# Splitting each gemm tile of a two-layer decoder trunk into a sweep over rounded weights and a sweep over low weights

### What is the reference?

```python
D_MODEL, SEQ, DEC_BATCH, DEPTH, P_DIM, RET_HEADS, CONV_CH = 2048, 256, 8, 2, 256, 8, 1024
for i in range(DEPTH):
    hn = _rms_norm(x, g_pre[i])
    z = hn @ w_in[i]                          # 2048 x 7168, float32
    q, k, v, g_r, a, b, g_c = jnp.split(z, SPLITS, axis=-1)
    ...                                       # retention over 8 heads, gated by g_r
    u = a * jax.nn.sigmoid(b)
    ...                                       # causal depthwise conv, layer norm, silu
    c = (c @ w_pw2[i] + b_pw2[i]) * jax.nn.silu(g_c)       # 1024 x 1024
    m = jnp.concatenate([ret_out, c], axis=-1) @ w_out[i]  # 2048 x 2048
    h = x + _rms_norm(m, g_post[i])
    e = _rms_norm(p[i] @ w_ple[i], g_ple[i])               # 256 x 2048
    x = h + jax.nn.sigmoid(h @ w_ple_gate[i]) * e          # 2048 x 2048
```

### What does the change do?

A tile is done in two sweeps. The first goes over all contraction tiles and does the two matmuls on the rounded weights; the second goes over them again and does the one on the low weights. The wait at the start of a tile is for `whi`; the wait for `wlo` stands between the sweeps. The small matmuls of `among` keep their place by the count of matmuls in the tile, and the waits of `k_wait` stand ahead of each pair of the first sweep. `first_two`, `next_one` and `three_tiles` are as they were.

```diff
             pe.wait_ge(acc_free[bank], bank_free_at(l, quad))
             if fresh:
-
-                pe.wait_ge(s.lo_ready, slab + (SLABS * l + 1))
-            for k in range(k_tiles):
-                if k_wait:
-                    k_wait(k)
-                if k in among:
-                    among[k]()
-                w = at + P * k
+                pe.wait_ge(s.hi_ready, slab + (SLABS * l + 1))
+
+            for n in range(3 * k_tiles):
+                if n % 3 == 0 and n // 3 in among:
+                    among[n // 3]()
+                k = n // 2 if n < 2 * k_tiles else n - 2 * k_tiles
+                if n < 2 * k_tiles:
+                    if k_wait and n % 2 == 0:
+                        k_wait(k)
+                elif fresh and k == 0:
+                    pe.wait_ge(s.lo_ready, slab + (SLABS * l + 1))
+                weights_k = (w_hi if n < 2 * k_tiles else w_lo)[:, at + P * k:at + P * k + P]
                 hi, lo = operands(k)
-                pe.matmul(accum[bank][:, 0:R], w_hi[:, w:w + P], hi, start=k == 0, stop=False)
-                pe.matmul(accum[bank][:, 0:R], w_hi[:, w:w + P], lo, start=False, stop=False)
-                mm = pe.matmul(accum[bank][:, 0:R], w_lo[:, w:w + P], hi, start=False, stop=k == k_tiles - 1)
+                mm = pe.matmul(accum[bank][:, 0:R], weights_k, lo if n < 2 * k_tiles and n % 2 else hi, start=n == 0,
+                               stop=n == 3 * k_tiles - 1)
             mm.then_inc(s.tile_done, 1)
```

### Where does the old version spend its time?

One profiled execution on the slowest core, in us unless ns is written; L12 is line 12 of the kernel. 1 busy time (PEld: TensorE's weight loads), 2 busy tenths in 40 slices (PEclk: granted clock), 3 DMA queues, 4 the chain that ended last, 5 costly groups with the idle time before them and its releaser, 6 DMA issues.

```text
span 1184.8 us, 25278 instructions
## 1 busy us (share of the span) xinstructions
PE 1174.8 (99%) x9810; PEld 1164.9 (98%) x9810; DVE 922.6 (78%) x1487; ACT 610.8 (52%) x923; POOL 81.9 (7%) x102
## 2 busy tenths in 40 slices
PE   8999999999999999999999999999999999999998
PEld 8999999999999999999999999999999999999998
DVE  7999899999986543687779988999999774336863
ACT  7344655555556445544543435556665554465341
POOL 0000000000000012101120000000000000121000
PEclk9999999999999999999999999999999999999999
DMA  9556755555554654434556665555555556543462
GB/s 312 199 204 215 226 202 183 212 180 196 200 200 162 242 178 142 178 108 172 184 204 221 219 190 209 186 192 193 210 206 180 179 191 220 178 174 111 159 220 85
DMA packets 44329, 225.81 MB, mean 191 GB/s; under 512 B 6496, under 2 KB 13152, under 8 KB 20704
## 3 DMA queue, kind: packets, MB, share of 16 engines
q1 hardware_dynamic: 34832, 202.90, 49.5%
q10 hardware_dynamic: 9424, 21.90, 5.2%
HBM read 210.97 MB, written 13.81 MB: 190 GB/s over the span
## 4 chain that ended last, share of the span: by engine, by line
PE 75%; DVE 13%; DMA 4%; issue 4%; ACT 2%; DVEq 1%; SPq 0%; ACTq 0%
PE accum_all L494 22%; PE accum_all L495 22%; PE accum_all L496 22%; DVE wlo L1120 4%; DMA raw<-w_in 4%; DVE tmp L1196 2%; DVE c_buf L1196 2%; ACT whi L757 2%; PE accum_all L585 1%; PE accum_all L586 1%; PE accum_all L587 1%; DMA x<-x_t 1%; PE ps L510 1%; PE ps L560 0%; DVE zw L1294 0%
## 5 line engine op out<-in xcount | busy, mean ns | idle before, releaser
L494 PE MATMUL accum_all<-a_hi,whi 128*128 128x264 f32 x2016 | 576.3, 286 | 0.0
L495 PE MATMUL accum_all<-a_lo,whi 128*128 128x264 f32 x2016 | 571.3, 283 | 0.0
L496 PE MATMUL accum_all<-a_hi,wlo 128*128 128x264 f32 x2016 | 571.0, 283 | 0.0
L1120 DVE TENSOR_TENSOR wlo<-raw,whi 128x2048 fp32r<-128x2048 f32 x182 | 420.8, 2313 | 170.3 <-ACT whi L757 169.9
L757 ACT ACTIVATE whi<-raw 128x2048 fp32r<-128x2048 f32 x182 | 347.8, 1913 | 155.0 <-DMA raw<-w_in 79.8
L494 PEld LDWEIGHTS accum_all<-a_hi,whi 128*128 128x128 f32 x2016 | 379.7, 188 | 3.9 <-issue 3.2
L495 PEld LDWEIGHTS accum_all<-a_lo,whi 128*128 128x128 f32 x2016 | 380.0, 188 | 0.8
L496 PEld LDWEIGHTS accum_all<-a_hi,wlo 128*128 128x128 f32 x2016 | 378.2, 188 | 0.0
L494 PE MATMUL accum_all<-b_hi,whi 128*128 128x264 f32 x672 | 191.0, 284 | 0.0
L495 PE MATMUL accum_all<-b_lo,whi 128*128 128x264 f32 x672 | 190.4, 283 | 0.0
L496 PE MATMUL accum_all<-b_hi,wlo 128*128 128x264 f32 x672 | 190.3, 283 | 0.0
(11 more groups left out here) (219 smaller groups left out, 1257.5 us busy)
## 6 DMA issues: line engine op xcount, KB each, us to landing
raw<-w_in SPq DMA_DIRECT2D x108, 1024.0 KB, 4.8
raw<-w_out SPq DMA_DIRECT2D x32, 1024.0 KB, 4.8
raw<-w_gate SPq DMA_DIRECT2D x32, 1024.0 KB, 4.9
s_new<-s_ret ACTq DMA_DIRECT2D x16, 512.0 KB, 3.6
ss_out<-s_new ACTq DMA_DIRECT2D x16, 512.0 KB, 2.7
raw<-w_pw SPq DMA_DIRECT2D x8, 1024.0 KB, 4.8
x<-x_t SPq DMA_DIRECT2D x4, 528.0 KB, 7.6
raw<-w_in SPq DMA_DIRECT2D x8, 256.0 KB, 8.1
```

Of the source, the lines that this page charges most:

```text
L494: pe.matmul(accum[bank][:, 0:R], w_hi[:, w:w + P], hi, start=k == 0, stop=False)
L495: pe.matmul(accum[bank][:, 0:R], w_hi[:, w:w + P], lo, start=False, stop=False)
L496: mm = pe.matmul(accum[bank][:, 0:R], w_lo[:, w:w + P], hi, start=False, stop=k == k_tiles - 1)
L1120: v.tensor_tensor(wlo[:, slot, :], raw[:, side, :], whi[:, slot, :].bitcast(F32), ALU.subtract).then_inc(s.lo_ready, 1)
```

### How fast was the old version?

| what | value |
|---|---|
| median of 3 runs | 1189.43 us (1187.87 to 1189.97) |
| the profiled execution | 1186.66 us, its span 1184.8 us |
| PE busy | 1174.8 us (99%), 9810 matmuls |
| PEld busy | 1164.9 us (98%), 9810 loads |
| DVE busy | 922.6 us (78%) |
| ACT busy | 610.8 us (52%) |
| DMA | 225.81 MB, mean 191 GB/s |
| one matmul of the three, mean | 286, 283 and 283 ns |
| one weight load | 188 ns |
| DVE making `wlo` of a slab | 2313 ns, 182 times |
| ACT making `whi` of a slab | 1913 ns, 182 times |
| granted PE clock | 0.999 |
| first matmuls of the triple begun in 70 to 80, 400 to 410 and 640 to 650 us | 29, 28 and 28 |

### What was predicted before the run?

PE was taken to bound the kernel nearly everywhere: 1090 us of tiles, 62 us for heads' small matmuls, 32 us for start, norms and tail. Gain and loss summed to about zero, giving 1189.3 us, range 1185.5 to 1193.5 us.

### Faster or slower?

The edit cost 0.52% of the run time.

The change takes 1193.97 us (median of 4 runs, 1193.78 to 1195.41) beside 1188.76 us of the kernel before (median of 4 runs, 1187.87 to 1189.97). The medians differ by 5.2 us. The ratio of the runs, which is not the quotient of the two medians (1.0044), is 1.0052, with a 95% interval of 1.0040 to 1.0064. The change is slower, by 5 to 7 us.

The account below looks back on a forecast made before the run.

Parts of the forecast that it names:

- I see no reason for another distance between starts.: Matmuls of all tiles: with matmuls, weight loads and their pairing unchanged, starts stay 120.8 ns apart, so no change in time.
- That wait ends nothing here: Wait for low weights at a tile's start: relaxing it by 3.9 us gains only about 0 to 1 us.
- should be met long before: Added wait for low weights inside a tile, between the sweeps: already satisfied when reached, so no loss.
- The loss in the tiles that take operands as they come: Last contraction tile wanted 1.8 us sooner; only layer 1's first tile expected to feel it, by up to 1 us.
- The strongest way to a slower kernel: Three first full tiles, two first pointwise tiles: operands just in time, PE waits 7 us in all, about 1196.5 us.

### Why was the prediction wrong?

The prediction was 1189.3 us with a range of 1185.5 to 1193.5 us, and a chance of 0.68 for no difference; the change takes 1193.97 us, slower by 0.4 to 0.6%. The main cause is the order of the matmuls: in the sweep over the rounded weights a matmul begins 122.3 ns after the one before it, where the old order, and the sweep over the low weights, have 120.8 ns. That makes a full tile 5.846 us long and no longer 5.80 us, and comes to 7.2 us over the 8544 matmuls of the changed tiles in the two traces, whose spans also differ by 7.2 us. Another 1.2 us at layer 1's first tile is offset by waits elsewhere that became shorter. The new order with the old waits took 1193.88 us beside 1186.90 us for the kernel before; the new waits in the old order took 1186.16 us.

- The step that failed is "I see no reason for another distance between starts." The prediction put the change of that distance at nothing. It took 120.8 ns for a property of a matmul of this shape. It is the mean of a row of distances between 116 and 129 ns that the order and the addresses of the operands fix, and another order has another mean. With matmuls end to end on PE for nearly the whole span, 1.5 ns on two matmuls of three is the size of the whole loss.
- What in the order matters was narrowed down, not settled. Three sweeps, each with one operand half over all slices, take 1187.82 us, so it is not the sweeping. With both matmuls of a pair reading the same half the kernel still takes 1194.13 us with the same distances, so it is not the turning between the two halves. With every matmul reading the slice of contraction tile 0 the uneven distances are gone and the kernel takes 1188.55 us, though the same weights are still loaded twice in a row, and at the same distance as where each is loaded once (121.3 and 121.3 ns in one stage, 120.0 and 120.0 ns in another); so it is not those alone, and the moving operand's steps are part of it. Moving the low halves by 128 bytes changed the single distances and brought the first sweep's mean to 122.0 ns. The rhythm of two matmuls on a slice and then the next slice ran at 122.3 ns; one on each slice, or three as in the old order, ran at 120.8 ns. Which part of the chip makes it so, and whether the steps of the weights have a share, no run here tells.
- "That wait ends nothing here", said of the wait for the low weights at a tile's start, was right as far as the runs show: the trace before has no wait of PE for low weights after the kernel's first tiles, and with the new waits in the old order, where a tile may begin two matmuls ahead of its low weights, the ratio was 0.9995 (0.9986 to 1.0005).
- The added wait inside a tile "should be met long before": right. It costs nothing in the old order, and in the change's trace the matmul behind it comes 120 ns after the one before it as a mean, and at most 126 ns in any full tile.
- The loss in the tiles that take operands as they come, put at up to 1 us in the first tile of layer 1 alone, was right in mechanism and place and somewhat too small: that tile took 7.04 us where it had taken 5.80 us, 1.2 us more, of which PE stood idle for 0.7 us. In the other kernels that make this tile in two sweeps it took 7.2 to 9.1 us. The strongest way to a slower kernel, 7 us of such waits over five tiles, didn't happen; the kernel is slower for another reason.
- The share of busy time gave no warning: PE was 99% busy before and is 99% busy after. The Trainium skill, page "Perfetto Trace Analysis", section "Identifying the Most-Contended Engine", says that the busy share of matmuls is no good measure of the distance to the limit, and points to the arithmetic done against the peak and to the share of the weight loads instead. The trace agrees with the first; the share of the weight loads is 98% in both kernels and sees as little, while the matmuls in 60 us of full work, a count of the arithmetic done, went from 499 in the old order to 495.
- The Trainium skill, page "TensorE: Matmul & The Clock Gate", section "Back-to-back issue gap", gives a gap of N/2.4 + 2.5 ns for a matmul by itself, an estimate of 112.5 ns for the 264 columns here, and says that in a stream weight load and matmul set the spacing together. The means here are 120.0 to 122.3 ns by order and addresses, which that section doesn't speak of; the measurement decides.

### What carries over to other kernels?

Where matmuls follow each other without gaps, a reordering that keeps every count can still move the time, as it did here, so the distance between starts should be measured for the new order on one tile before a sum is built on the old one; count matmuls in a fully busy stretch, since the busy share doesn't show it. A distance of 1.5 ns is nothing until it is multiplied by some five thousand. A wait that ended nothing in the profile gained nothing by being moved, and an order that wants operands sooner made a wait where there had been none. Where such effects offset each other, as with the low halves moved, the total alone hides what changed, and the stages have to be read one by one.

### What did the runs show of the hardware that was not expected?

The distances between starts of equal matmuls (128x128 weights, 264 columns, 32-bit, full clock) aren't equal: they run from 115 to 129 ns, in a row that returns from tile to tile in one order, and the old order's row comes round after 24 matmuls, or 8 slices. Moving the low halves by 128 bytes changed the row of the sweep that reads them (from 126 to 121 ns at the second place, from 122 to 128 ns at the fifth) and left the row of the other sweep, to within 2 ns. With the moving operand at a fixed address the same row of matmuls ran at one of two levels, 121.3 ns in layer 1's first stage and 120.0 ns in layer 0's last one, and at either in the tiles of the retention heads, where the level changed only after small matmuls; no reason was found here. The weights were loaded again for every matmul, 9810 loads for 9810 matmuls, also where two matmuls in a row use the same weights.
